# Query products of one layer placed singly between token sums, instead of as whole blocks at every tenth token

### Which function is being tuned?

```python
def peer_ffn(h, w_query, sub_keys, u_tab, v_tab):       # h: 512 x 1024
    q = (hf @ w_query).reshape(M, H, 2, PEER_DQ // 2)   # 8 heads, 2 halves of 128
    s = jnp.einsum('mhpc,hpnc->mhpn', q, sub_keys)      # 128 keys per half
    top_s, top_i = lax.top_k(s, K)                      # K = 16
    ...                                                 # 16 best pairs: ids and softmax gates g
    def block(args):                                    # 128 tokens at a time
        xb, idb, gb = args
        u = jnp.take(u_tab, idb, axis=0)                # 128 experts per token
        v = jnp.take(v_tab, idb, axis=0)
        act = jax.nn.gelu(jnp.einsum('nkd,nd->nk', u, xb)) * gb
        return jnp.einsum('nk,nkd->nd', act, v)
```

### What does the change do?

`product` can now issue a part of its 16 matmuls; the waits stand with the first, the signal with the last. `pe_query_piece` issues one matmul of the query products; the scores of a block follow after the sixth matmul of the next block. In p = 1, after each token sum from k = 3 to k = 87, one or two matmuls are issued (in turn), where whole products stood after tokens 8, 18, ... 78. The last scores move from k = 88 to k = 90.

```diff
-    def product(self, pe, b, xT, by_row):
+    PIECES = 2 * KD
+
+    def product(self, pe, b, xT, by_row, pieces=range(PIECES)):
...
-        pe.wait_ge(self.loaded[b % self.count], 16 * (b // self.count + 1))
-        if b >= 2:
-            pe.wait_ge(self.taken, b - 1)
         w = self.bufs[b % self.count].rearrange("p (k c) -> p k c", k=KD)
-        for a in range(2):
+        for n in pieces:
+            a, d = divmod(n, KD)
...
+            if n == 0:
+                pe.wait_ge(self.loaded[b % self.count], 16 * (b // self.count + 1))
+                if b >= 2:
+                    pe.wait_ge(self.taken, b - 1)
...
+            if n == self.PIECES - 1:
+                last.then_inc(self.used, 1)
...
+    def pe_query_piece(self, pe, hf, x):
+
+        i, n = divmod(x, self.w.PIECES)
+        if x == 0:
+            pe.wait_ge(self.norms.x_there, KD * (self.n(hf) + 1))
+        self.w.product(pe, self.firsts[hf] + 4 + i, self.xT, False, (n,))
+        if i and n == 5:
+            self.pe_scores(pe, hf, i - 1)
...
                     if p == 1:
-                        if k % 10 == 8 and k // 10 < PH:
-                            tail0.pe_query(pe, 1, k // 10)
-                        if k == 88:
+                        for x in range(max(0, k - 2) * 3 // 2, max(0, k - 1) * 3 // 2):
+                            if x < PH * weights.PIECES:
+                                tail0.pe_query_piece(pe, 1, x)
+                        if k == 90:
                             tail0.pe_scores(pe, 1, PH - 1)
```

More of the change, by code:

```diff
@@ L350, in load @@
         sp.dma_start(self.bufs[b % self.count], src).then_inc(self.loaded[b % self.count], 16)
-    def product(self, pe, b, xT, by_row):
+    PIECES = 2 * KD
+    def product(self, pe, b, xT, by_row, pieces=range(PIECES)):
         nc = self.nc
-        pe.wait_ge(self.loaded[b % self.count], 16 * (b // self.count + 1))
-        if b >= 2:
-            pe.wait_ge(self.taken, b - 1)
         w = self.bufs[b % self.count].rearrange("p (k c) -> p k c", k=KD)
-        for a in range(2):
+        for n in pieces:
+            a, d = divmod(n, KD)
             out, cols = self.ps[:, b % 2, a * HALF:(a + 1) * HALF], slice(a * P, (a + 1) * P)
[L361 to L366, removed]
+            if n == 0:
+                pe.wait_ge(self.loaded[b % self.count], 16 * (b // self.count + 1))
+                if b >= 2:
+                    pe.wait_ge(self.taken, b - 1)
+            if by_row:
+                last = nc.tensor.matmul(out, xT[:, d, cols], w[:, d], start=d == 0, stop=d == KD - 1)
+            else:
+                last = nc.tensor.matmul(out, w[:, d, cols], xT[:, d], start=d == 0, stop=d == KD - 1)
+            if n == self.PIECES - 1:
+                last.then_inc(self.used, 1)
     def result(self, b):
```

### What does the profiler show before the change?

The page is one execution under the profiler, slowest core; times in us unless marked ns, Lnnn a source line. Parts: engine busy times, 40 slices in busy tenths (PEclk is TensorE's granted clock), DMA queues, the critical chain, the costliest instruction groups (busy, mean ns, idle before and its releaser), DMA issues.

```text
span 3521.9 us, 23707 instructions
## 1 busy us (share of the span) xinstructions
PE 2346.7 (67%) x7944; PEld 1095.5 (31%) x7944; DVE 1823.8 (52%) x4661; ACT 274.4 (8%) x503; POOL 1941.5 (55%) x2053
## 2 busy tenths in 40 slices
PE   8892649965688338993599536994489602970198
PEld 7672423323453224242342223233152100210022
DVE  0318585168415884538550685709832387328700
ACT  2211001011100000201000000201010000000000
POOL 0004464666555664666446664666626666666665
PEclk9696759965899659996599757997599856995599
DMA  4236898999999997999979997999959999999998
GB/s 174 69 120 226 312 402 295 359 362 381 352 356 366 385 397 298 344 377 402 350 280 370 368 397 297 342 373 403 397 208 365 369 380 362 363 364 379 359 385 330
DMA packets 314043, 1181.70 MB, mean 336 GB/s; under 512 B 35761, under 2 KB 36289, under 8 KB 302401
## 3 DMA queue, kind: packets, MB, share of 16 engines
q0 software_dynamic: 294912, 1073.87, 80.2%
q1 hardware_dynamic: 19008, 106.31, 8.1%
HBM read 1177.95 MB, written 2.10 MB: 335 GB/s over the span
## 4 chain that ended last, share of the span: by engine, by line
another core or an unknown queue 29%; PE 29%; issue 18%; DVE 12%; DMA 7%; POOL 2%; ACT 2%; SPq 0%; DVEq 0%; ACTq 0%
PE main_bank L333 11%; PE main_bank L365 10%; DVE main_ring L299 7%; DMA main_ring<-in_u,main_idi 3%; PE main_bank L363 3%; DMA main_ring<-in_v,main_id_by_slot 3%; POOL main_ring L264 2%; PE main_bank L498 1%; PE main_bank L686 1%; PE main_bank L668 1%; DMA main_w_block<-in_w_ab 1%; PE main_bank L411 0%; PE main_bank L676 0%; DMA main_w_block<-in_w_c_in 0%
## 5 line engine op out<-in xcount | busy, mean ns | idle before, releaser
L264 POOL DMA_INDIRECT main_ring<-in_u,main_idi x1024 | 960.4, 938 | 821.7 <-DVE main_idi L202 291.8
L271 POOL DMA_INDIRECT main_ring<-in_v,main_id_by_slot x1024 | 977.4, 954 | 743.8 <-PE main_bank L333 524.5
L333 PE MATMUL main_bank<-main_ring,main_lhs 128*32 128x512 f32 x4096 | 1326.4, 610 | 69.1 <-DMA main_ring<-in_v,main_id_by_slot 50.7
L299 DVE CUSTOM_DVE_ANT_0 main_ring<-main_ring,main_bank 128x1024 f32<-128x1024 f32 x1024 | 1220.1, 1219 | 132.7 <-issue 75.6
L365 PE MATMUL main_bank<-main_xT,main_w_block 128*128 128x256 f32 x1408 | 467.8, 462 | 393.3 <-issue 345.8
L333 PEld LDWEIGHTS main_bank<-main_ring,main_lhs 128*32 128x32 f32 x4096 | 337.1, 110 | 1032.7 <-issue 717.5
L365 PEld LDWEIGHTS main_bank<-main_xT,main_w_block 128*128 128x128 f32 x1408 | 315.1, 228 | 540.0 <-issue 454.2
L314 DVE TENSOR_TENSOR main_resid<-main_bank,main_resid 128x1024 f32<-128x1024 f32 x8 | 9.8, 1224 | 728.5 <-remote 435.4
L323 PE MATMUL main_bank<-main_ident,main_act_out 128*128 128x128 f32 x8 | 3.1, 390 | 382.9 <-DVE main_act_out L309 197.9
L411 PE MATMUL main_bank<-main_ident,main_rows 128*128 128x128 f32 x128 | 28.5, 415 | 170.5 <-ACT main_rows L392 156.3
L152 DVE MAX8 main_top<-main_scores 128x8 f32<-128x128 f32 x128 | 27.3, 280 | 185.7 <-ACT main_scores L460 177.0
(11 more groups left out here) (186 smaller groups left out, 1324.0 us busy)
## 6 DMA issues: line engine op xcount, KB each, us to landing
main_w_block<-in_w_query SPq DMA_DIRECT2D x32, 1024.0 KB
main_w_block<-in_w_ab SPq DMA_DIRECT2D x24, 1024.0 KB
main_ring<-in_u,main_idi POOLq DMA_INDIRECT x1024
main_ring<-in_v,main_id_by_slot POOLq DMA_INDIRECT x1024
main_w_block<-in_w_c_in SPq DMA_DIRECT2D x16, 1024.0 KB
main_w_block<-in_w_out SPq DMA_DIRECT2D x8, 1024.0 KB
main_w_block<-in_w_c_out SPq DMA_DIRECT2D x8, 1024.0 KB
main_att_bias<-in_att_bias SPq DMA_DIRECT2D x16, 256.0 KB
```

What stands on the lines that cost most here:

```text
L264: nc.gpsimd.indirect_dma_start(self.ring[n % self.bufs], None, self.u[p // NT], bass.IndirectOffsetOnAxis(self.choice.idi[:, p % 2, k:k + ...
L271: nc.gpsimd.indirect_dma_start(self.ring[n % self.bufs], None, self.v[p // NT], bass.IndirectOffsetOnAxis(self.idT[:, p % 2, t:t + 1], 0)) ...
L299: self.nc.vector.tensor_tensor_reduce(out=row, in0=row, in1=self.ps[:, 6:8], scale=1.0, scalar=0.0, op0=ALU.mult, op1=ALU.add, accum_out=s ...
L333: last = self.nc.tensor.matmul(self.ps[j * GROUP:(j + 1) * GROUP, 6 + a], self.lhs[:, t * GROUP:(t + 1) * GROUP], self.ring[n % self.bufs] ...
```

### How fast was the old version?

| what | before |
|---|---|
| time, median of 3 runs | 3522.6 us (3518.4 to 3525.39) |
| the profiled execution, time | 3523.71 us |
| the profiled execution, span | 3521.9 us |
| PE busy | 2346.7 us (67%) |
| POOL busy | 1941.5 us (55%) |
| DVE busy | 1823.8 us (52%) |
| ACT busy | 274.4 us (8%) |
| DMA, mean rate over the span | 336 GB/s |
| mean granted TensorE clock | 0.796 |

### What did the forecast say?

TensorE was taken to bound tile 1's sums: 85 tokens (213 us), eight scores (8 us) and the first three tokens (about 2 us) make 223 us against 148 us, about 75 us more: 3597 us, range 3570 to 3625.

### Faster or slower?

Change in run time: +2.5%.

The changed kernel takes 3611.49 us (median of 8 runs, 3596.63 to 3617.77) against 3522.38 us for the kernel before: 89 us more, a ratio of 1.0253 with a 95% interval of 1.0237 to 1.0269. It is slower.

A forecast was written before the change was run, and what follows sets the result against it.

The forecast's parts named there:

- TensorE is nearly the whole bound from tile 1's first token to the last scores, at full clock: Tile 1's token sums: ten tokens cycle in about 17 us with only 1.31 us of row wait; granted clock already 1.00.
- A token between query matmuls takes 1.83 us in place of 0.59 us: Tile 1, tokens 3 to 87: query products fill all 128 columns, so each token stands alone, 1.83 us instead of 0.59.
- A query matmul takes 0.45 us, so a token with 1.5 of them takes 2.50 us: Tile 1, tokens 3 to 87: 0.45 us per matmul from the 7.17 us block; 85 tokens at 2.50 us are 213 us.
- What follows shifts by the whole difference, about 75 us: After tile 1's last scores: the nine-row ring lets nothing else run ahead, so everything later moves about 75 us.
- If tokens and query matmuls did overlap, DMA would set the pace and the time would fall to about 3499 us: Opposing case in tile 1's sums: 148 us would fall to 124 us, time about 3499 us; chance of faster 0.08.

### Why was the prediction right, and by what it was short?

The kernel became 89 us slower (3522.38 to 3611.49 us). The main cause is that TensorE lost the overlap between neighbouring token sums of tile 1 (p = 1): they run side by side in four 32-column groups of the array, and a 128-column query matmul between every two of them keeps each from starting until the one before is done. The number that shows it: with no query matmul moved, but the tokens of that tile in an order in which neighbours share a column group, the kernel before took 3596.18 us, 72 us more than the 3524.12 us it took beside that run. And with the query matmuls still set in finely, but three after every second token, it took 3524.52 us, the time of before; with six after every fourth, 3504.53 us, 0.5% faster than before.

Point by point:

- *TensorE is nearly the whole bound from tile 1's first token to the last scores, at full clock.* Right. From 937 to 1087 us TensorE is busy for 135.51 us before and 150.00 us after, at a granted clock of 0.97 and 1.00, while DMA falls from 333 to 223 GB/s and GpSimd waits for TensorE to free ring buffers.
- *A token between query matmuls takes 1.83 us in place of 0.59 us.* Right: in the timelines read after the change a token hands over to a query matmul 1.83 or 1.84 us after it starts, and three or four neighbours together take 1.87 or 1.88 us.
- *A query matmul takes 0.45 us, so a token with 1.5 of them takes 2.50 us.* This is the term that was mis-sized. One query matmul behind a token takes 0.63 us and two take 1.06 us: 0.43 us each, and 0.20 us for the first. A block of sixteen hides that in its sum; taken in sixteenths, 7.17 us gives 0.45 us and loses the price of the visit. A token took 2.68 us, 0.18 us more than forecast, 15 us for 85 tokens. That is most of what the stretch came to above the forecast, 239.7 us and not 223 us; the rest is small: the first three tokens took 3.43 us and not about 2, and the three tokens between the last query matmul and the last scores, 1.87 us, had been left out.
- *What follows shifts by the whole difference, about 75 us.* Nearly. The stretch grew by 91.8 us, and tile 1's sums as a whole by 86.1 us. The tokens behind the stretch, 65.4 us before, took 59.8 us after, but they are 39 and 37, because the last scores moved by two tokens; at 1.7 us a token (65.4 / 39) some 3 of these 6 us are the two tokens, and only the rest came back. The final 89 us lies 3 us above the 86.1 us. The two traces drift by as much elsewhere: tile 1's sums began 2.8 us earlier after the change, so they end 83 us later, and at the same point of the next five tiles the shift is 85, 86, 84, 87 and 88 us. So no cause is given for those 3 us.
- *If tokens and query matmuls did overlap, DMA would set the pace and the time would fall to about 3499 us.* They do not overlap, so the change cannot do this. But the bound itself was real: with six query matmuls after every fourth token DMA ran at a share of 1.00 and 392 GB/s, and the kernel took 3504.53 us.

The rival cause is the visits themselves: that going from token sums to the 128-column products and back costs something each time, whatever the tokens do. It has a part, but the smaller one. Of the 91.8 us by which the stretch grew, 67.6 us appear with the overlap taken away by the token order and no visit added. The other 24 us fit the visits: 78 more of them (86 where there were 8), at 0.20 us in front of the first query matmul and about 0.10 us more for a token that hands over to one (1.83 us) than for a token with another of its column group behind it (1.73 us), are 23 us. That the 0.20 us are a weight load which nothing hides was not tested. It fits the trace of the changed kernel, where such a load takes 0.19 us on the mean; in these rows (PEld is the weight load) the load of the 128-column weights starts together with its matmul, 0.84 us after the end of the load before it:

```profile
981.08 0.11 PEld L333 LDWEIGHTS main_bank<-main_ring,main_lhs 128*32 128x32 f32 x1 [0.32 <-issue]
982.03 0.30 PEld L369 LDWEIGHTS main_bank<-main_xT_query,main_w_block 128*128 128x128 f32 x2 [0.84 <-issue]
982.03 0.70 PE L369 MATMUL main_bank<-main_xT_query,main_w_block 128*128 128x256 f32 x2
```

The Trainium skill, in "TensorEngine Tiling (Array Packing)", section "Key Properties", states that going from one tiling mode to another, not only from tile to tile, drains TensorE. The traces agree: the query matmul starts only 1.83 us after a lone token, and its visit costs 0.20 us beyond its matmuls. They do not tell such a drain from a query matmul that merely waits for the columns of the token before it.

### What carries over to other kernels?

Before setting small pieces of work between instructions of another kind, look at whether those instructions are cheap because they stand next to each other: compare the time of one alone with the time of a row of them (here 1.83 us against 0.59 us a token). If they overlap, interleave at the width of the overlap (groups of four tokens were 0.5% faster than whole blocks, groups of one 2.5% slower), and size a piece as the first of its visit, not as a fraction of a block.

### What did the runs show of the hardware that was not expected?

Two, three and four neighbouring tokens in different 32-column groups took 1.85, 1.87 and 1.88 us, almost exactly the 1.83 us of one. The overlap is therefore nearly free up to four, and pairs alone, with 1.67 us a token and its query matmuls in place of 2.68 us, already brought the kernel back to its time of before. The Trainium skill, in "TensorE: Matmul & The Clock Gate", section "Measured speedup vs the span model", gives 2.38 times for three column tiles of 512 columns; here three tokens side by side took 1.87 us, 2.9 times as fast as three at the 1.83 us of a lone one, and 2.8 times as fast as three at the 1.73 us of tokens that follow each other in one column group, so the gain measured here is higher.
